# Gating unit of a hybrid decoder block mixed with channels on partitions, the layer norm's weight and bias folded in after the mix

### What is the reference?

```python
u, v, q, k, vg, r, g_lr, gate_a, gate_b = jnp.split(rms_norm(x) @ W_in + b_in, split_points, axis=-1)
v = layer_norm(gelu(v), ln_w, ln_b)                     # over 1024 channels
w = jnp.where(tril, w_s, 0)                             # 8 groups, 128 x 128 positions
mixed = einsum('gts,bnsgc->bntgc', w, v) + b_s          # per group of 128 channels
ya = gelu(u) * mixed
yb = gla(q, k, vg, log_sigmoid(g_lr @ w_gk2 + b_gk) / 16, r, gla_norm_w)   # gated linear attention
h = x + (sigmoid(gate_a) * (ya @ W_a) + sigmoid(gate_b) * (yb @ W_b)) @ W_out
y = rms_norm(h + SwiGLU(rms_norm(h)))
```

### Which lines change?

The mix takes `v` as the stationary operand, so that channels come out on partitions, all eight groups in bank 4. The norm weight is a number per partition (`lnw_cols`, loaded as 1024 single numbers); the norm bias times the row sums of the mixing weights, plus b_s, is made early by TensorE in bank 4 and copied out as `offset`. `u` is turned first. The two loads broadcast to 128 partitions are replaced by one row of 4 KB and the columns.

```diff
@@ SyncE
                     sp.wait_ge(block_used, max(KEY_BLKS[-1], EARLY_DONE) + 1)
-                    sp.dma_start(lnw_bc[:, :], lnw.partition_broadcast(P)).then_inc(lnw_landed, 16)
-                    sp.dma_start(lnb_bc[:, :], lnb.partition_broadcast(P)).then_inc(lnb_landed, 16)
+                    sp.dma_start(lnb_row[:, :], lnb.rearrange("(a n) -> a n", a=1)).then_inc(lnb_landed, 16)
+                    with nc.allow_non_contiguous_dma("a column of numbers per channel group"):
+                        sp.dma_start(lnw_cols[:, :], lnw.rearrange("(k p) -> p k", p=P)).then_inc(lnw_landed, 16)
@@ GpSimd
             pool.tensor_tensor(swt[:, :, :], swt[:, :, :], swm[:, :].unsqueeze(1).broadcast_to([P, GROUPS, T]), ALU.mult
                                ).then_inc(swt_ready, 1)
+            pool.wait_ge(lnb_landed, 16)
+            pool.tensor_tensor(bias_diag[:, :, :], ident[0:T, 0:T].unsqueeze(1).broadcast_to([T, GROUPS, T]),
+                               par[0:T, K_SGUB:K_SGUB + GROUPS].unsqueeze(2).broadcast_to([T, GROUPS, T]), ALU.mult).then_inc(diag_bias_ready, 1)
             pool.wait_ge(cum_ready, HEADS)
             pool.memset(sc[:, :, :], 0.0).then_inc(sc_zeroed, 1)
@@ ScalarE
             high(19)
+            a.wait_ge(row_sums_done, 1)
+            a.activation(sums_row[:, :], bank[7][0:1, :], ACT.Copy).then_inc(sums_row_ready, 1)
             high(20)
...
             high(24)
             lift("ga1")
+            a.wait_ge(offset_done, 1)
+            a.activation(offset[:, :], bank[4][:, :], ACT.Copy).then_inc(offset_ready, 1)
...
-            a.wait_ge(vn_ready, 1)
             for n in range(4):
                 y_high(n)
...
-            a.wait_ge(ya_turned, 1)
-            a.activation(ya_t[:, :, :], bank[6][:, :].rearrange("p (k t) -> p k t", t=T), ACT.Copy).then_inc(ya_t_ready, 1)
             lift("vg0")
@@ VectorE
             low(23)
-            ve.wait_ge(lnw_landed, 16)
-            ve.wait_ge(v_centered, 1)
-            ve.tensor_tensor(v[:, :], v[:, :], lnw_bc[:, :], ALU.mult).then_inc(v_weighed, 1)
             low(24)
-            ve.wait_ge(lnb_landed, 16)
-            ve.wait_ge(v_weighed, 1)
-            ve.tensor_tensor(v[:, :], v[:, :], lnb_bc[:, :], ALU.add).then_inc(vn_ready, 1)
...
-            ve.wait_ge(u_ready, 1)
-            for n in range(GROUPS):
-                ve.wait_ge(mixed, n // 4 + 1)
-                ve.scalar_tensor_tensor(u[:, n * P:(n + 1) * P], bank[4 + n // 4][0:T, n % 4 * P:(n % 4 + 1) * P],
-                                        par[0:T, K_SGUB + n:K_SGUB + n + 1], u[:, n * P:(n + 1) * P], ALU.add, ALU.mult).then_inc(ya_ready, 1)
+            def by_channel(t):
+                return t.rearrange("p (k t) -> p k t", t=T)
+
+            ve.wait_ge(mixed, 1)
+            ve.wait_ge(lnw_landed, 16)
+            ve.tensor_tensor(ya_t[:, :, :], by_channel(bank[4][:, :]), lnw_cols[:, :].unsqueeze(2).broadcast_to([P, KD, T]),
+                             ALU.mult).then_inc(mixed_weighed, 1)
+            ve.wait_ge(offset_ready, 1)
+            ve.wait_ge(mixed_weighed, 1)
+            ve.tensor_tensor(ya_t[:, :, :], ya_t[:, :, :], by_channel(offset[:, :]), ALU.add).then_inc(mixed_offset, 1)
+            ve.wait_ge(u_turned, 1)
+            ve.wait_ge(mixed_offset, 1)
+            ve.tensor_tensor(ya_t[:, :, :], ya_t[:, :, :], by_channel(bank[6][:, :]), ALU.mult).then_inc(ya_t_ready, 1)
@@ TensorE
             pe.wait_ge(zmin_ready, 2 * HEADS + 1)
+            pe.wait_ge(swt_ready, 1)
+            pe.matmul(bank[7][0:1, :], ones[:, 0:1], swt[:, :, :].rearrange("p g t -> p (g t)"), start=True, stop=True).then_inc(row_sums_done, 1)
             turn(bank[4], q_scaled, HEADS, q_turned)
...
             group("ga1", own, R_GA + 1)
+            pe.wait_ge(diag_bias_ready, 1)
+            pe.wait_ge(sums_row_ready, 1)
+            pe.wait_ge(qd_ready, 1)
+            pe.wait_ge(lnb_landed, 16)
+            for n in range(GROUPS):
+                pe.matmul(bank[4][:, n * T:(n + 1) * T], lnb_row[:, n * P:(n + 1) * P], sums_row[:, n * T:(n + 1) * T],
+                          start=(n == 0), stop=False, skip_group_check=True)
+            pe.matmul(bank[4], ones[0:T, :], bias_diag[:, :, :].rearrange("p g t -> p (g t)"), start=False, stop=True, skip_group_check=True
+                      ).then_inc(offset_done, 1)
             pe.wait_ge(sc_ready, WIN)
...
             pe.wait_ge(sc_scaled_ready, WIN)
+            pe.wait_ge(offset_ready, 1)
             for n in range(4):
                 score_sums_of_x(n)
...
-            pe.wait_ge(vn_ready, 1)
-            pe.wait_ge(swt_ready, 1)
+            pe.wait_ge(v_centered, 1)
             pe.wait_ge(y_ready, 4)
             for n in range(GROUPS):
-                mm = pe.matmul(bank[4 + n // 4][0:T, n % 4 * P:(n % 4 + 1) * P], swt[:, n, :], v[:, n * P:(n + 1) * P], start=True, stop=True)
-                if n % 4 == 3:
-                    mm.then_inc(mixed, 1)
+                mm = pe.matmul(bank[4][:, n * T:(n + 1) * T], v[:, n * P:(n + 1) * P], swt[:, n, :], start=True, stop=True)
+            mm.then_inc(mixed, 1)
             pe.wait_ge(y_ready, KD)
+            pe.wait_ge(u_ready, 1)
+            turn(bank[6], u, KD, u_turned)
...
-            def turn_gated():
-                pe.wait_ge(ya_ready, GROUPS)
-                turn(bank[6], u, KD, ya_turned)
-
             attended(0)
-            attended(1, between=turn_gated)
+            attended(1)
             pe.wait_ge(ya_t_ready, 1)
```

More of the change, by code:

```diff
@@ L147, in build @@
         xt = sb("xt", 172, [P, KD, SEQ])
-        lnw_bc, lnb_bc = sb("lnw_bc", 116, [P, D]), sb("lnb_bc", 120, [P, D])
+        lnb_row, sums_row, offset = sb("lnb_row", 116, [1, D]), sb("sums_row", 172, [1, HALF]), sb("offset", 150, [P, HALF])
         q, q_scaled = sb("q", 124, [T, HALF]), sb("q_scaled", 126, [T, HALF])
@@ L192, in build @@
         swm = sb("swm", 201.9375, [P, T])
+        bias_diag, lnw_cols = sb("bias_diag", 120, [T, GROUPS, T]), sb("lnw_cols", 207.53125, [P, KD])
         ss, sd, rstd = small[:, 0:4], small[:, 4:8], small[:, 8:12]
@@ L216, in build @@
             sem("mask_landed"), sem("mask_ready"), sem("swt_landed"), sem("swm_landed"))
-        lnw_landed, lnb_landed, gn_landed, fw_landed, xo_copied = (
-            sem("lnw_landed"), sem("lnb_landed"), sem("gn_landed"), sem("fw_landed"), sem("xo_copied"))
+        lnb_landed, lnw_landed, row_sums_done, sums_row_ready, offset_done, offset_ready, diag_bias_ready = (
+            sem("lnb_landed"), sem("lnw_landed"), sem("row_sums_done"), sem("sums_row_ready"), sem("offset_done"), sem("offset_ready"),
+            sem("diag_bias_ready"))
+        gn_landed, fw_landed, xo_copied = (
+             sem("gn_landed"), sem("fw_landed"), sem("xo_copied"))
         consts_set, keep_set, x_hi_ready, x_ready, bias_hi_ready, bias_ready = (
@@ L242, in build @@
             sem("v_ready"), sem("bn_ready"), sem("bn_done"), sem("v_sd_ready"), sem("v_rstd_ready"), sem("v_centered"))
[L243 to L246, removed]
+        swt_ready, u_ready, mixed, u_turned = sem("swt_ready"), sem("u_ready"), sem("mixed"), sem("u_turned")
+        mixed_weighed, mixed_offset, ya_t_ready = sem("mixed_weighed"), sem("mixed_offset"), sem("ya_t_ready")
         silu_r_ready, r_weighed, o_squared, o_sd_ready, o_rstd_ready, yb_ready = (
```

### What does the profiler show before the change?

One profiled execution on the slowest core, in us unless ns is written; L12 is line 12 of the kernel. 1 busy time (PEld: TensorE's weight loads), 2 busy tenths in 40 slices (PEclk: granted clock), 3 DMA queues, 4 the chain that ended last, 5 costly groups with the idle time before them and its releaser, 6 DMA issues.

```text
span 268.4 us, 2773 instructions; the slowest of 8 cores (264.2 to 268.4 us)
## 1 busy us (share of the span) xinstructions
PE 244.0 (91%) x1002; PEld 161.1 (60%) x1002; DVE 209.7 (78%) x219; ACT 192.8 (72%) x210; POOL 13.3 (5%) x17
## 2 busy tenths in 40 slices
PE   1559999999899999999999999999999999789791
PEld 1522785777677788778963475535465655456440
DVE  1386839989999989795957999576997959973874
ACT  4596858698699869387869956596967938653853
POOL 4000047000100010000000000000000000000000
PEclk9977999999999999999999999999999999999998
DMA  6999999969849999999999999999999999999901
GB/s 145 261 341 331 340 303 344 333 238 335 272 200 299 297 388 328 304 344 332 303 326 328 308 343 353 341 332 355 336 338 348 353 344 314 336 308 336 348 12 40
DMA packets 13230, 81.44 MB, mean 303 GB/s; under 512 B 1824, under 2 KB 2272, under 8 KB 4256
## 3 DMA queue, kind: packets, MB, share of 16 engines
q1 hardware_dynamic: 13216, 81.26, 90.9%
HBM read 80.99 MB, written 0.26 MB: 303 GB/s over the span
## 4 chain that ended last, share of the span: by engine, by line
PE 47%; DMA 21%; DVE 17%; ACT 7%; issue 5%; SPq 1%; ACTq 0%; DVEq 0%
DMA raw<-wstream 21%; DVE w_lo L680 9%; PE acc L1034 9%; PE acc L1029 9%; PE acc L1044 9%; PE acc L1218 5%; PE acc L1054 4%; ACT w_hi L406 3%; PE acc L1258 2%; DVE cum L789 2%; PE acc L1205 1%; PE acc L1119 1%; DVE g L775 1%; ACT lifted L414 1%; PE acc L1087 1%
## 5 line engine op out<-in xcount | busy, mean ns | idle before, releaser
L680 DVE TENSOR_TENSOR w_lo<-raw,w_hi 128x2048 fp32r<-128x2048 f32 (+1 forms) x60 | 133.7, 2243 | 16.4 <-ACT w_hi L406 16.1
L406 ACT ACTIVATE w_hi<-raw 128x2048 fp32r<-128x2048 f32 (+1 forms) x60 | 109.8, 1850 | 26.5 <-DMA raw<-wstream 18.6
L1044 PE MATMUL acc<-raw,hw 128*64 128x512 f32 (+1 forms) x80 | 29.2, 512 | 0.6 <-issue 0.6
L414 ACT ACTIVATE lifted<-acc 64x512 f32<-64x512 f32 x25 | 14.8, 591 | 10.7 <-PE acc L1034 10.3
L1044 PEld LDWEIGHTS acc<-raw,hw 128*64 128x64 f32 x80 | 10.3, 136 | 15.4 <-issue 13.0
L1029 PE MATMUL acc<-w_hi,xw 128*128 128x512 f32 x64 | 18.5, 411 | 0.0
L1034 PE MATMUL acc<-w_lo,xw 128*128 128x512 f32 x64 | 17.3, 391 | 1.0 <-DVE w_lo L680 1.0
L1034 PE MATMUL acc<-w_lo,h_t 128*128 128x512 f32 x56 | 16.1, 408 | 2.1 <-DVE w_lo L680 2.0
L1029 PE MATMUL acc<-w_hi,h_t 128*128 128x512 f32 x56 | 15.9, 406 | 0.0
L1054 PE MATMUL acc<-xw,w_hi 128*128 128x512 f32 x64 | 15.4, 392 | 0.1
L1034 PEld LDWEIGHTS acc<-w_lo,h_t 128*128 128x128 f32 x56 | 9.9, 188 | 8.8 <-DVE w_lo L680 4.6
(11 more groups left out here) (219 smaller groups left out, 350.0 us busy)
## 6 DMA issues: line engine op xcount, KB each, us to landing
raw<-wstream SPq DMA_DIRECT2D x70, 1024.0 KB, 13.6
xt<-x_t SPq DMA_DIRECT2D x4, 512.0 KB, 8.4
raw<-kstream SPq DMA_DIRECT2D x4, 512.0 KB, 15.4
raw<-wstream SPq DMA_DIRECT2D x2, 512.0 KB, 24.6
lnw_bc<-lnw SPq DMA_DIRECT2D x1, 512.0 KB, 17.7
lnb_bc<-lnb SPq DMA_DIRECT2D x1, 512.0 KB, 18.5
gk_raw<-w_gk SPq DMA_DIRECT2D x1, 256.0 KB, 19.6
swt<-sgu_wt SPq DMA_DIRECT2D x1, 256.0 KB, 14.6
```

Source lines behind the costliest of these rows:

```text
L406: a.activation(w_high(b), w_raw(b), ACT.Copy).then_inc(hi_ready, 1)
L414: a.activation(lifted_to(grp)[:, 0:n], bank_of(grp)[T:P, 0:n], ACT.Copy).then_inc(lifted, 1)
L680: ve.tensor_tensor(w_low(b), w_raw(b), w_high(b), ALU.subtract).then_inc(lo_ready, 1)
L1044: mm = pe.matmul(dst, lhs(k), w[:, k, :], start=(first and k == 0), stop=(last and k == n - 1), skip_group_check=used == 0)
```

### How fast was the old version?

| | before |
|---|---|
| time, median of 3 runs | 271.89 us (270.82 to 272.55) |
| span of the profiled execution, slowest core | 268.4 us (cores 264.2 to 268.4) |
| TensorE / VectorE / ScalarE / GpSimd busy | 91% / 78% / 72% / 5% |
| moved by DMA, mean rate | 81.44 MB, 303 GB/s |
| DMA share and rate, 70 to 80 us | 0.68, 251 GB/s |
| DMA share and rate, 90 to 100 us | 0.99, 356 GB/s |
| DMA share and rate, 130 to 140 us | 0.95, 301 GB/s |
| DMA share and rate, 160 to 180 us | 1.00, 343 GB/s |

### What happened to the run time?

The kernel now needs 5.4% more time.

The changed kernel takes 285.49 us (median) against 271.36 us for the kernel before, run beside it: a ratio of 1.0537, 95% interval 1.0481 to 1.0594, or 14.1 us more. The profiled execution has a span of 284.1 us (cores 277.1 to 284.1). DMA moved 80.40 MB instead of 81.44, at a mean of 283 GB/s instead of 303; VectorE's busy time fell from 209.7 to 207.9 us. Two executions ran with some cores at a lower granted clock (0.82 to 0.88) and count in the medians but not in the ratios: 303.47 us of this kernel, and 291.88 us of the kernel with the wait alone, further down.

The account below looks back on a forecast made before the run. The prediction took TensorE to set when raw buffers come free and the weight stream to set the end. Delay of 13.3 us, less 3.4 of queue and a little caught up, gave plus 8.5 us: 280.4 us, range 273.5 to 286.5.

Parts of the forecast that it names:

- the stalled memset: GpSimd's score-tile memset waits for the bias row, landing about 102.5 us; VectorE's masked copies start near 104.6, 8.7 us late.
- the start of the score sums: On TensorE, score sums wait for ScalarE's offset copy until about 117 us, 13 us late; 3.6 us of new matmuls hide inside.
- what reaches the end: At the kernel's end: 13.3 us late minus 3.4 us of weight queue, less a little for work caught up: plus 8.5 us.
- The saved megabyte: In the weight stream: two 512 KB loads taken out, about 3.1 us of transfer at 343 GB/s.
- side branch: Bias row lands soon after issue, nothing stalls, queue absorbs the offset's wait, saved megabyte gives back 3 us: 269 us.

### Why was the prediction right on the direction and short on the size?

**The main cause.** The changed kernel takes 285.49 us against 271.36, and its 14.1 us are TensorE's delay ahead of the gb0 group of weights (15.1 us on the profiled cores), in two nearly equal parts. The first is a wait in GpSimd's order: its memset of the score tile came behind the landing of the norm bias and ran at 101.94 us instead of 69.55. This wait alone, put into the kernel before, cost 6.9 us (278.21 us); taken out of the changed kernel, it gave back 6.2 (279.32 us). The second, the 8.0 us that then remained, is the work that makes the offset (norm bias times row sums, plus b_s): with the wait gone and the offset left out too, the kernel took 270.33 us, no different from before (270.70).

**Right: the stalled memset.** The forecast said that the small load would wait behind the queued weight blocks like the large one, that the masked copies would start near 104.6 us, and that TensorE would wait for VectorE. The trace shows 102.99 us, VectorE idle for 8.89 us and TensorE for 5.99. The wait alone, put into the kernel before, made the same stall (8.27 and 5.79 us).

**Right in time, wrong in mechanism: the start of the score sums.** The forecast was about 117 us, since TensorE would wait for ScalarE's copy of the offset, with the new matmuls hidden in that wait. They started at 117.83, and the agreement is luck: the copy was done at 115.05, and TensorE was still at work. Its granted clock had fallen to 0.50 while it waited for the weights, so the offset's matmuls and the score tile's sums took 9.4 us; the matmuls alone, put at 3.6 us and hidden, took 5.6. With TensorE kept busy in the gap they took 5.0, the score sums then did wait for the copy (from 115.32 us), and the kernel took 283.93 us. So nothing was hidden: the matmuls were the path. With the bias tile made early and the memset first, TensorE had no wait there, and the kernel still took 276.49 us.

**Wrong: what reaches the end.** The forecast let the queue of weight blocks take 3.4 us of the delay, and engines catch up about 1.4 more, which gave 280.4 us. The queue was indeed used up: blocks issued at 126 to 140 us landed after 5.0 us instead of 8.3, and the DMA engines stood still from 116 to 128 us. But the end didn't profit: in the five kernels measured that were late, gb0 started 5.6 to 15.1 us late and the time was 5.8 to 14.1 us longer, one for one within 1.0 us. This is the term that was mis-sized: it measured about zero instead of 4.8 us. The trace shows why the shorter queue gave nothing back. From 126 to 200 us TensorE was busy almost without a break, before the change (first line) and after it (second line; busy us of TensorE first, DMA share and GB/s last):

```profile
126.00:200.00 74.00, 73.11 (x305) 42.60 (x304) 60.05 (x62) 58.04 (x61) 0.00 (x0) 1.00 0.99 334
126.00:200.00 74.00, 73.32 (x316) 45.90 (x315) 56.08 (x56) 55.05 (x62) 0.00 (x0) 1.00 0.86 289
```

In neither kernel does an engine wait there for a weight block, so a block that lands sooner shortens nothing, and TensorE had no idle time in which to catch up. It carried its lateness along: 15.1 us at gb0, 15.3 at the first matmul that takes `ya_t` (152.86 against 137.54), and 14.7 and 15.8 where the last two long waits for a block begin (217.29 and 242.24 against 202.60 and 226.45). Those two blocks landed no sooner after their issue than before: 17.94 and 24.66 us against 16.83 and 24.83. This is read from the traces; no run changed the queue alone.

**The saved megabyte.** The forecast's side branch, 269 us if nothing stalls and 3 us come back, didn't happen either. With no stall and no offset the kernel started the score sums at 101.18 us instead of 103.62, and took 270.33 us: the DMA engines then ran out of free buffers and were busy only 67% of the time from 120 to 130 us. The first of the two blocks that end the chain was issued 2.9 us sooner (199.72 us against 202.60), but took 20.32 us to land instead of 16.83. So the early start was lost in the stream, as a late one was not made up by it. On this reading, fewer bytes help only where the transfers, and not the release of buffers, are what the next block waits for.

### What carries over to other kernels?

An engine with 5% busy time is no safe place for a wait: what stands behind it in its order waits as well, and a memset that nobody looks at can hold up three engines. A small load issued behind a deep queue lands nearly as late as a large one (17.0 us against 18.5), so whatever waits for it is best kept out of every order that matters; issuing it before the queue fills was not tried. A wait that only guards a place in SBUF can go when the tile gets another place, as the bias tile made early shows. Small preparatory matmuls placed on a full TensorE cost their own time and can cost its clock too.

### What was not expected of the hardware?

The granted TensorE clock fell not only after a wait. With the bias tile early, TensorE shows as busy all through 102 to 108 us, but with matmuls that have one row of weights (1 x 64 moving) and then 64 rows; the clock went from 1.00 through 0.87 to 0.50 (from 2.4 to 1.2 GHz), and the sums behind them took 3.45 us instead of 1.89. With 24 more matmuls of 128 rows put ahead of the same small matmuls, the clock stayed at 1.00 through them and through the sums (108.24 to 113.21 us); what decides between the two is not shown.

GpSimd made the same bias tile (64 x 512) in 1.04 us while VectorE was idle, and in 3.01 us while VectorE subtracted the high from the raw weights beside it (100.37 to 102.61 us, with the memset first; 1.04 to 3.03 us on the eight cores of that run). In "GPSIMD Engine Reference", Specifications, the Trainium skill says that GpSimd shares its SBUF interfaces with VectorE, with contention against instructions that have two SBUF inputs; the subtraction is one of those, and on this core the trace agrees.

The load of the weight columns is 4 KB in 1024 numbers. Packets under 512 bytes rose from 1824 to 2833, and in the changed kernel's profile the two microseconds from 100 to 102 moved 945 small packets and only 45 GB/s; in the profile with the memset first about as many went through from 98 to 102 us at 323 to 365 GB/s, so the packets alone do not set the rate. "DMA: Bandwidth & Descriptors", Rules for kernel authors, in the Trainium skill has it that a strided last dimension becomes one descriptor per element; the count, 1009 more packets for 1024 numbers, agrees.
